# Two memory-key chunks taken in turns at the kernel's start, and a low-first first block in its feed-forward

## The chip, the cores and the metric

One core of a Trainium2 chip runs the whole program. The metric is the device time of one execution in microseconds (us). Five engines work side by side, each on its own instruction list: TensorE (PE in the profile; its weight loads are PEld), VectorE (DVE), ScalarE (ACT), GpSimd (POOL) and SyncE (SP, which here only issues transfers). They meet through semaphores.

## The reference

The input is `x` (256 rows by 2048), with a memory `mem` of the same size. The first block is two layers; each projects `x`, runs three kinds of attention, and mixes and normalises the result. The part of it that matters here is the third attention, whose keys and values come from the memory alone:

```python
kv = jnp.einsum('bmd,dn->bmn', mem, w_mem_kv)     # 256 x 2048 by 2048 x 1024, for each layer
k_mem, v_mem = jnp.split(kv, 2, axis=-1)
```

The second block ends in a feed-forward over `h`, normalised first:

```python
f = rms_norm(h, g_ffn_pre[l])
f = jnp.square(jax.nn.relu(f @ w_ff1[l])) @ w_ff2[l]     # 2048 -> 8192 -> 2048
h = h + rms_norm(f, g_ffn_post[l])
```

## The kernel before, in words

**Split products.** Each matrix product is made of three. A number is held as a high part (rounded to fp32r by ScalarE, a copy `high<-raw`) and a low part (what is left, `low = raw - high`, a VectorE subtraction). Activations lie in the same way in `yhl` (memory and mixed values) and `xhl` (the input of a layer). A product is high times high, high times low and low times high.

**Blocks.** Weights are read in 512 KB blocks through a ring of four buffers (`raw`, `high`, `low`). `plan` lists *chunks* (256 or 512 output columns) and numbers their blocks; that number is the order on every engine. A chunk of keys, queries or gates is "flipped": the weights are the stationary operand, a block holds four tiles of 128 input rows by 256 columns, and the chunk has four blocks. For a flipped block, `with_high` issues 8 matmuls of 512 columns (the high weights against high and low activations side by side), and `with_low` 8 matmuls of 256 columns (the low weights against the high activations). Of a chunk's four blocks the first and third take the high weights first, the second and fourth the low weights first. I write H3 and L3 for the high and low parts of block 3.

**What follows a chunk.** `acc` holds four PSUM banks, two for each of two chunks at work. When a flipped chunk is complete ScalarE copies its second half out (`cross_out`), VectorE adds that to the first (`fold`), and ScalarE copies the sum to its place (`copied_out`), which raises `kq_ready` for keys. A new chunk waits in `acc_released` for the one before the last. ScalarE's order is written by `slots`: it rounds block b, and then does the side work `mem_side(b - 3)`.

**The start.** Blocks 0 to 31 are of the memory: keys 0 and 1 of layer 0 (`("mk", 0, 0)` with blocks 0 to 3, `("mk", 0, 1)` with 4 to 7), then values (`mv`, blocks 8 to 15), and the same of layer 1. The memory arrives by rows in four column quarters; TensorE transposes it in eight units of four 128-square transposes (`mem_unit`, line 595), a quarter being two units. For each unit ScalarE writes the high part (line 910, `hi_ready`) and VectorE the low part (line 1273, `xt_ready`). A quarter covers the input rows of one flipped block, so block i of either chunk needs units 2i and 2i+1. SP issues memory quarter and weight block in turns; from block 4 on each weight transfer waits until the low part of the block four before is made (`low_taken`). When units 6 and 7 are transposed, GpSimd issues the four quarters of `x` into the buffer that held the memory, one for each two finished blocks.

**The feed-forward.** Its first two chunks `("f1", 0, 0)` and `("f1", 0, 1)` already run in turns, block by block, with units 0 and 1 transposed before them and 2 to 7 between them (lines 846 to 856). Ahead of them stand 36 matmuls that keep TensorE at work while the rows are normalised (`spin`, line 803). `xhl` is written by ScalarE (line 1191) and VectorE (line 1732).

Of the kernel before, what the change touches and what calls it, by code (L numbers as in the profile page):

```python
# [40 lines left out]
S = 256  # L41
# [23 lines left out]
CW = 512  # L65
# [28 lines left out]
def plan(a):  # L94

    by, chunk_at, accs = {}, {}, []

    def chunk(key, w, col, width=CW, flipped=False, nk=None, row0=0, kt0=0, kts=KT):
        nk = nk or 2 * CW // width
        c = by[key] = Chunk(key, w, col, width, nk, flipped, row0, kt0, kts // nk)  # L100
        if key[0] != "nar":
            c.acc = len(accs)
            accs.append(c)
        return c

    def place(c, i):
        g = len(chunk_at)
        c.blocks.append(g)
        chunk_at[g] = (c, c.order[i])

    def run(*chunks):

        for i in range(chunks[0].n):
            for c in chunks:
                place(c, i)

    def add(key, w, col, **k):
        run(chunk(key, w, col, **k))

    def flip(key, w, col):  # L120
        add(key, w, col, width=256, flipped=True)

    for l in range(DEPTH):
        for m in range(2):
            flip(("mk", l, m), a["w_mem_kv"][l], 256 * m)
        add(("mv", l), a["w_mem_kv"][l], HM * HD)
    for l in range(DEPTH):
        w = a["w_in"][l]
        add(("fv", l, 0), w, C_FV)
        add(("nar", l), w, C_IK, width=NAR, nk=8, flipped=True)  # L130
        for m in range(2):
            flip(("mg", l, m), w, C_MG + 256 * m)
        for m in range(3):
            flip(("fg", l, m), w, C_FG + 256 * m)
        for m in range(3):
            flip(("fq", l, m), w, C_FQ + 256 * m)
            flip(("fk", l, m), w, C_FK + 256 * m)
        add(("fv", l, 1), w, C_FV + CW, width=256)
        for m in range(2):
            flip(("mq", l, m), w, C_MQ + 256 * m)  # L140
        for m in range(4):
            flip(("iq", l, m), w, C_IQ + 256 * m)
        add(("dv", l, 0), w, C_DV)
        for m in range(3):
            flip(("dg", l, m), w, C_DG + 256 * m)
        for m in range(3):
            flip(("dq", l, m), w, C_DQ + 256 * m)
            flip(("dk", l, m), w, C_DK + 256 * m)
        add(("dv", l, 1), w, C_DV + CW, width=256)
        for n, (col, width) in enumerate(COLS):  # L150
            c = chunk(("o", l, n), a["w_out"][l], col, width=width)
            if n == 0:
                c.order = [0, 1, 2, 6, 7, 3, 4, 5]
            run(c)
    w = a["w_in_2"][0]
    for m in range(4):
        if m % 2 == 0:
            add(("v2", m // 2), w, 2048 + CW * (m // 2))
        flip(("val", m), w, 3072 + 256 * m)
        flip(("gt", m), w, 4096 + 256 * m)  # L160
    for m in range(4):
        flip(("q2", m), w, 256 * m)
        flip(("k2", m), w, 1024 + 256 * m)
    w = a["w_out_2"][0]
    oa0, oa1 = (chunk(("oa", n), w, CW * n, kts=6) for n in range(2))
    for c, i in ((oa0, 0), (oa0, 1), (oa1, 0), (oa0, 2), (oa1, 1), (oa1, 2)):
        place(c, i)
    for n in range(2, 4):
        add(("oa", n), w, CW * n, kts=6)
    for n, (col, width) in enumerate(COLS):  # L170
        add(("ob", n), w, col, width=width, nk=2, row0=768, kt0=6, kts=10)
    for q in range(NQ):
        f1 = [("f1", q, j) for j in range(8)]
        if q == 0:

            run(*[chunk(k, a["w_ff1_2"][0], D * q + 256 * j, width=256, flipped=True) for j, k in enumerate(f1[:2])])
        for j, k in enumerate(f1):
            if q or j >= 2:
                flip(k, a["w_ff1_2"][0], D * q + 256 * j)
        for n, (col, width) in enumerate(FCOLS):  # L180
            add(("f2", q, n), a["w_ff2_2"][0], col, width=width, row0=D * q)
    return by, chunk_at, accs
# [44 lines left out]
def build(nc, a, out):  # L227
    by, chunk_at, acc_users = plan(a)
    with ExitStack() as ctx:
# [258 lines left out]
        def _(pe):  # L488
# [110 lines left out]
            def operands_ready(c, i):  # L599

                k, first = c.name, c.nk * i // 2 + c.nk // 2
                if k[0] in ("mk", "mv"):
                    pe.wait_ge(xt_ready, first)
                elif k[0] == "fv" and k[2] == 0:
                    pe.wait_ge(hi_ready, 8 + 8 * k[1] + first)
                elif k == ("v2", 0):
                    pe.wait_ge(hi_ready, 24 + first)
                elif k in (("f1", 0, 0), ("f1", 0, 1)):
                    pe.wait_ge(xt_ready, 32 + first - (0 if i % 2 else 1))
                elif k[0] in ("o", "oa", "ob", "f2") and k[-1]:  # L610

                    pass
                elif k[0] == "o":

                    pe.wait_ge(yt_ready, 16 * k[1] + HF + HM + (2 * i - 4 if 3 <= i < 6 else 0))
                elif k[0] == "oa":
                    pe.wait_ge(yt_ready, 32 + 2 * i + 2)
                elif k[0] == "ob" and i == 0:
                    pe.wait_ge(yt_ready, 32 + H2)
                elif k[0] == "ob":  # L620
                    pe.wait_ge(ct_ready, i)
                elif k[0] == "f2":
                    pe.wait_ge(yt_ready, 40 + 8 * k[1] + i + 1)

            def weight_block(g, rows=(0, 1), between=None):
# [14 lines left out]
                wh, wl = part(high, g), part(low, g)  # L640
                tiles = [(t, c.kt0 + c.nk * i + t, s) for t in range(c.nk) for s in rows[:len(outs)]]

                xl_last = k[0] == "fv" and k[2] == 0 or k == ("v2", 0)

                def low_rows(stop):
# [7 lines left out]
                def with_high(start, stop):  # L653
                    pe.wait_ge(high_ready, g + 1)
                    for t, kt, s in tiles:
# [5 lines left out]
                        if k[0] == "nar":  # L661
                            pe.matmul(outs[s], wh[:, t, at], vh, start=first, stop=False)
                            ins = pe.matmul(outs[s], wh[:, t, at], vl, start=False, stop=last)
                        elif c.flipped:
                            vhl = both[:, :, kt, :] if both is not None else flat(xhl[:, kt])
                            ins = pe.matmul(acc[:, 2 * (c.acc % 2) + s, :], wh[:, t, at], vhl, start=first, stop=last)  # L666
                        elif xl_last:
                            pe.matmul(outs[s], vh[:, at], wh[:, t, :], start=first, stop=False)  # L668
                        else:
                            pe.matmul(outs[s], vh[:, at], wh[:, t, :], start=first, stop=False)  # L670
                            ins = pe.matmul(outs[s], vl[:, at], wh[:, t, :], start=False, stop=last)  # L671
                    return None if xl_last else ins

                def with_low(stop):
                    low_taken(pe, g)
                    for t, kt, s in tiles:
# [3 lines left out]
                        if k[0] == "nar":  # L680
                            ins = pe.matmul(outs[s], wl[:, t, at], vh, start=False, stop=last)
                        elif c.flipped:
                            ins = pe.matmul(acc[:, 2 * (c.acc % 2) + s, S:2 * S], wl[:, t, at], vh, start=False, stop=last)  # L683
                        else:
                            ins = pe.matmul(outs[s], vh[:, at], wl[:, t, :], start=False, stop=last)  # L685
                    return ins
# [1 line left out]
                if xl_last:  # L688
# [3 lines left out]
                    else:  # L692
                        with_high(i == 0, False)
                        with_low(False)
                    ins = low_rows(i == c.n - 1)
                elif c.blocks.index(g) % 2:
                    with_low(False)
                    if between:
# [113 lines left out]
            mem_unit(1)  # L812
            for b in range(LAYER0):

                for u in (2 * b + 2, 2 * b + 3):
                    if u < 8:
                        mem_unit(u)
                weight_block(b)
                if 8 <= b < 24 and b % 2 == 1:
                    u = (b - 8) // 2  # L820
# [78 lines left out]
        def _(act):  # L899
# [132 lines left out]

            for u in range(8):
                unit_high(("memT", u), yh[:, 2 * u:2 * u + 2, :])
                if u == 3:
                    act.wait_ge(high_ready, 1)
                if u % 2 and u > 1:
                    round_block(u // 2)

            def mem_side(b):  # L1040
                new, name = ends(b, "mk"), ends(b, "mv") or ends(b - 1, "mk")
                if new:
                    cross_out(new)
                if name:
                    copied_out(name)
                if 8 <= b < 24 and b % 2 == 1:
                    u = (b - 8) // 2
                    unit_high(("xT", u), xh[:, 2 * u:2 * u + 2, :])

            slots(round_block, mem_side, 0, LAYER0, 4)  # L1050
            last_sides(round_block, mem_side, 0, LAYER0)
            act.wait_ge(tables_landed, 32)

# [188 lines left out]
        def _(dve):  # L1242
# [135 lines left out]
            dve.tensor_copy(part(high, 0), part(raw, 0)).then_inc(high_ready, 1)  # L1378
            for u in range(8):
                unit_low(("memT", u), yh[:, 2 * u:2 * u + 2, :], yl[:, 2 * u:2 * u + 2, :], u + 1)  # L1380
                if u % 2:
                    low_block(u // 2)

            def mem_side(b):
                new = ends(b, "mk")
                if new:
                    fold(new)
                if 8 <= b < 24 and b % 2 == 1:
                    u = (b - 8) // 2
                    unit_low(("xT", u), xh[:, 2 * u:2 * u + 2, :], xl[:, 2 * u:2 * u + 2, :], 8 + u + 1)  # L1390

            slots(low_block, mem_side, 0, LAYER0, 4)
            last_sides(low_block, mem_side, 0, LAYER0)


# [399 lines left out]
        def _(sp):  # L1795
# [12 lines left out]
                    sp.dma_start(dst, rows[:, :, col:col + c.width]).then_inc(landed_in, 16)  # L1808

            for g in range(FF0 + NQ * FF_SLOTS):  # L1810
                if g < 4:

                    at = slice(CW * g, CW * g + CW)
                    sp.dma_start(x[:, :, at], mem_rows[:, :, at]).then_inc(mem_landed[g], 16)
                c, i = chunk_at[g]
                r0 = c.row0 + c.nk * P * i
                load(g, c.w[r0:r0 + c.nk * P, :].rearrange("(t p) n -> p t n", p=P), c.col)
# [95 lines left out]
```

## Time and profile before

| | us |
|---|---|
| median of 3 runs (2162.85 to 2164.39) | 2163.04 |
| the profiled execution, whole | 2165.2 |
| its span, first to last instruction | 2163.3 |
| TensorE busy | 2136.5 (99% of the span) |
| VectorE, ScalarE, GpSimd busy | 1292.2, 1103.4, 408.4 |
| TensorE on the chain that ended last | 95% |
| mean granted TensorE clock | 0.996 |

Busy time of TensorE counts matmuls whose ends are modelled, so the start of the next group is the better clock reading: from start to start is what a group costs. The chain is the work that ended last, followed back through what released it.

### The profile page before, as it was taken

The page shows a single profiled execution, that of the slowest core. Times are in us where ns is not written, and L with a number is a line of the kernel's source. Part 1 is how long each engine was busy: PE and PEld are TensorE (multiplying, and loading weights), DVE is VectorE, ACT ScalarE, POOL GpSimd, SP SyncE. Part 2 cuts the span into 40 slices and gives each one's busy share as a digit, 9 for nine tenths or more (in the row PEclk, how much of TensorE's full clock was granted, in tenths as well). Part 3 has the DMA queues.
Part 4 walks back from the last instruction along what each step waited for, and adds up shares of the span by engine and source line. Part 5 has one row for each costly group of instructions (what it writes and reads, how often), then busy time and mean ns, then how long its engine had stood idle before and what let it go on. Part 6 is the DMA issues. An engine that isn't in the chain of part 4 may idle for free.

```text
span 2163.3 us, 29418 instructions
## 1 busy us (share of the span) xinstructions
PE 2136.5 (99%) x11726; PEld 1852.6 (86%) x11726; DVE 1292.2 (60%) x1873; ACT 1103.4 (51%) x1535; POOL 408.4 (19%) x176
## 2 busy tenths in 40 slices
PE   8999999999999999999999999999999999999998
PEld 7888888888888898888888888888888888888886
DVE  5554438765576437856578677766545555555555
ACT  4444654554464554555455455646535534544543
POOL 0000333442000334343007876000000000000000
PEclk9999999999999999999999999999999999999999
DMA  8666555665666655665656654646666666666664
GB/s 277 195 182 191 164 151 163 179 171 172 191 189 189 170 156 156 176 175 172 189 178 202 190 179 147 214 137 195 190 193 191 189 193 193 188 192 194 186 194 146
DMA packets 324376, 394.65 MB, mean 182 GB/s; under 512 B 20321, under 2 KB 252385, under 8 KB 323473
## 3 DMA queue, kind: packets, MB, share of 16 engines
q1 hardware_dynamic: 322592, 383.20, 58.9%
q0 software_dynamic: 1648, 9.58, 1.2%
q8 instruction: 93, 1.52, 0.3%
q14 instruction: 43, 0.34, 0.0%
HBM read 390.63 MB, written 2.10 MB: 182 GB/s over the span
## 4 chain that ended last, share of the span: by engine, by line
PE 95%; DVE 2%; ACT 1%; issue 1%; DMA 0%; SPq 0%; DVEq 0%; ACTq 0%
PE acc L666 34%; PE acc L683 18%; PE acc L685 13%; PE acc L670 12%; PE acc L671 12%; PE acc L668 1%; PE acc L649 1%; PE tb L595 1%; ACT high L905 1%; PE obank L769 1%; PE tb L747 1%; PE sbank L737 1%; PE sbank L795 1%; DVE low L482 0%; DMA x_nat<-in_mem 0%
## 5 line engine op out<-in xcount | busy, mean ns | idle before, releaser
L905 ACT ACTIVATE high<-raw 128x1024 fp32r<-128x1024 f32 (+1 forms) x728 | 761.8, 1050 | 772.9 <-PE acc L666 200.9
L482 DVE TENSOR_TENSOR low<-raw,high 128x1024 fp32r<-128x1024 f32 (+1 forms) x569 | 702.9, 1237 | 610.1 <-ACT high L905 607.0
L666 PE MATMUL acc<-xhl,high 128*128 128x512 f32 x3200 | 769.2, 392 | 1.2 <-issue 1.2
L666 PEld LDWEIGHTS acc<-xhl,high 128*128 128x128 f32 x3200 | 588.1, 189 | 115.4 <-issue 2.0
L482 POOL TENSOR_TENSOR low<-raw,high 128x1024 fp32r<-128x1024 f32 x160 | 400.8, 2510 | 713.4 <-ACT high L905 713.2
L683 PE MATMUL acc<-xhl,low 128*128 128x256 f32 x3200 | 435.8, 286 | 1.0 <-DVE xhl L1732 0.7
L683 PEld LDWEIGHTS acc<-xhl,low 128*128 128x128 f32 x3200 | 414.3, 191 | 16.9 <-DVE xhl L1732 1.1
L670 PE MATMUL acc<-high,yhl 128*128 128x512 f32 (+1 forms) x1044 | 384.1, 374 | 0.1
L671 PE MATMUL acc<-high,yhl 128*128 128x512 f32 (+1 forms) x1044 | 382.9, 373 | 0.0
L685 PE MATMUL acc<-low,yhl 128*128 128x512 f32 (+1 forms) x1044 | 244.5, 375 | 0.2
L670 PEld LDWEIGHTS acc<-high,yhl 128*128 128x128 f32 x1044 | 197.4, 189 | 34.9 <-DVE work L1588 0.5
L671 PEld LDWEIGHTS acc<-high,yhl 128*128 128x128 f32 x1044 | 197.3, 189 | 34.4
L685 PEld LDWEIGHTS acc<-low,yhl 128*128 128x128 f32 x1044 | 185.2, 189 | 34.4 <-DVE yhl L1364 1.0
L1263 DVE TENSOR_TENSOR acc<-acc,cross 128x512 f32<-128x512 f32 x103 | 71.5, 694 | 58.1 <-ACT cross L925 58.0
L1625 DVE SCALAR_TENSOR_TENSOR tb<-work,params,tb 128x256 f32<-128x256 f32 x232 | 93.5, 480 | 0.0
L937 ACT ACTIVATE sc<-sc,small 128x128 f32<-128x128 f32 x64 | 28.7, 448 | 98.7 <-DVE small L1339 98.7
L685 PE MATMUL acc<-low,xhl 128*128 128x512 f32 (+1 forms) x320 | 71.0, 355 | 0.0
L670 PE MATMUL acc<-high,xhl 128*128 128x256 f32 (+1 forms) x224 | 69.1, 331 | 0.0
L671 PE MATMUL acc<-high,xhl 128*128 128x256 f32 (+1 forms) x224 | 68.6, 329 | 0.0
L925 ACT ACTIVATE cross<-acc 128x512 f32<-128x512 f32 x104 | 60.4, 581 | 2.0 <-PE acc L666 2.0
L685 PEld LDWEIGHTS acc<-low,xhl 128*128 128x128 f32 x320 | 51.8, 189 | 8.6 <-issue 1.3
L670 PEld LDWEIGHTS acc<-high,xhl 128*128 128x128 f32 x224 | 42.5, 190 | 4.8 <-issue 0.7
(218 smaller groups left out, 1342.9 us busy)
## 6 DMA issues: line engine op xcount, KB each, us to landing
raw<-in_w_in SPq DMA_DIRECT2D x336, 512.0 KB, 3.7
raw<-in_w_ff SPq DMA_DIRECT2D x256, 512.0 KB, 4.4
raw<-in_w_out SPq DMA_DIRECT2D x91, 512.0 KB, 4.5
raw<-in_w_mem_kv SPq DMA_DIRECT2D x32, 512.0 KB, 5.2
raw<-in_w_out SPq DMA_DIRECT2D x10, 256.0 KB, 2.7
x_nat<-in_mem SPq DMA_DIRECT2D x4, 512.0 KB, 8.4
x_nat<-in_x POOLq DMA_DIRECT2D x4, 512.0 KB, 6.5
yf<-in_ln_gain POOLq DMA_DIRECT2D x2, 1024.0 KB, 5.2
```

What stands on the lines that cost most here:

```text
L482: eng.tensor_tensor(part(low, g), part(raw, g), part(high, g).bitcast(F32), ALU.subtract).then_inc(ready, 1)
L595: ins = pe.transpose(t[:, dt * S + s * P:dt * S + s * P + P], src[:, s, first + dt * P:first + dt * P + P], ident)
L666: ins = pe.matmul(acc[:, 2 * (c.acc % 2) + s, :], wh[:, t, at], vhl, start=first, stop=last)
L670: pe.matmul(outs[s], vh[:, at], wh[:, t, :], start=first, stop=False)
L671: ins = pe.matmul(outs[s], vl[:, at], wh[:, t, :], start=False, stop=last)
L683: ins = pe.matmul(acc[:, 2 * (c.acc % 2) + s, S:2 * S], wl[:, t, at], vh, start=False, stop=last)
L685: ins = pe.matmul(outs[s], vh[:, at], wl[:, t, :], start=False, stop=last)
L905: act.activation(part(high, g), part(raw, g), ACT.Copy).then_inc(high_ready, 1)
L925: act.activation(cross, crosses(c), ACT.Copy).then_inc(cross_ready, 1)
L937: ins = act.activation(sc[:, j % 2, s, 0:n], src, ACT.Exp, bias=nmx[:, r:r + 1], accum_out=rs[:, r:r + 1])
L1263: dve.tensor_tensor(out, accs(c), cross, ALU.add).then_inc(folded, 1)
L1625: ins = dve.scalar_tensor_tensor(out=cv[:, ct, :] if tap == TAPS - 1 else sums_at, in0=src, scalar=w, in1=sums_at, op0=ALU.mult, op1=ALU.add)
```

## The change

Three things are edited, and no arithmetic is removed.

1. **Memory keys in turns.** Blocks 0, 2, 4, 6 now belong to `("mk", 0, 0)` and 1, 3, 5, 7 to `("mk", 0, 1)`. Only units 0 and 1 stand ahead of block 0; units 2 and 3, 4 and 5, 6 and 7 stand ahead of blocks 1, 3 and 5. SP issues two weight blocks between memory quarters. ScalarE and VectorE make blocks 1, then 2 and 3, then 4 and 5 behind the units, and the later ones from block 6 in `slots`. Since both chunks end within one block of each other, `cross_out` and `fold` of the first are put at side step 6 and its `copied_out` at step 7.
2. **Transfers.** A memory quarter goes out ahead of blocks 0, 2, 4 and 6 (before: 0, 1, 2 and 3).
3. **Feed-forward block 0.** The low weights go first. They need only the high activations (`hi_ready`), waited for unit by unit. The first tile's high matmuls are each cut into two of 256 columns, as the low matmul has started that bank.

```diff
@@ plan
-        for m in range(2):
+        run(*[chunk(("mk", 0, m), a["w_mem_kv"][0], 256 * m, width=256, flipped=True) for m in range(2 * (l == 0))])
+        for m in range(2 * l):
             flip(("mk", l, m), a["w_mem_kv"][l], 256 * m)
@@ weight_block, with_high
+                            if crossed and t == 0:
+                                bank = acc[:, 2 * (c.acc % 2) + s, :]
+                                pe.matmul(bank[:, 0:S], wh[:, t, at], vh, start=False, stop=False)
+                                pe.matmul(bank[:, S:2 * S], wh[:, t, at], vl, start=False, stop=False)
+                                continue
@@ weight_block, with_low
+                            if crossed and s == 0 and t in (0, 2):
+                                pe.wait_ge(hi_ready, 32 + t // 2 + 1)
@@ weight_block
+                elif crossed:
+                    with_low(False)
+                    pe.wait_ge(xt_ready, 33)
+                    ins = with_high(False, False)
@@ TensorE, memory blocks
-                for u in (2 * b + 2, 2 * b + 3):
-                    if u < 8:
-                        mem_unit(u)
+                for u in {1: (2, 3), 3: (4, 5), 5: (6, 7)}.get(b, ()):
+                    mem_unit(u)
@@ ScalarE
-                if u == 3:
+                if u == 1:
                     act.wait_ge(high_ready, 1)
-                if u % 2 and u > 1:
-                    round_block(u // 2)
+                for g in {1: (1,), 3: (2, 3), 5: (4, 5)}.get(u, ()):
+                    round_block(g)
...
-                if new:
+                if new and b != 7:
                     cross_out(new)
-                if name:
+                if b == 6:
+                    cross_out(("mk", 0, 0))
+                if b == 7:
+                    copied_out(("mk", 0, 0))
+                if name and b != 8:
                     copied_out(name)
...
-            slots(round_block, mem_side, 0, LAYER0, 4)
+            slots(round_block, mem_side, 0, LAYER0, 6)
@@ VectorE: low_block and fold at the same places
@@ SP
-                if g < 4:
+                if g in (0, 2, 4, 6):
```

TensorE at the kernel's start, before: units 1, 2 and 3, block 0, and the first transposes of unit 4 (`tb<-consts,x_nat` is a transpose, line 666 the high part, line 683 the low part).

```order
L595 MATMUL tb<-consts,x_nat 128x128 [waits mem_landed0]
L595 MATMUL tb<-consts,x_nat 128x128 x3
L595 MATMUL tb<-consts,x_nat 128x128 [waits xt_ready,mem_landed1]
L595 MATMUL tb<-consts,x_nat 128x128 x3
L595 MATMUL tb<-consts,x_nat 128x128 [waits xt_ready,mem_landed1]
L595 MATMUL tb<-consts,x_nat 128x128 x3
L666 MATMUL acc<-yhl,high 128x512 [waits high_ready,xt_ready]
L666 MATMUL acc<-yhl,high 128x512 x7
L683 MATMUL acc<-yhl,low 128x256 [waits low_ready]
L683 MATMUL acc<-yhl,low 128x256 x7
L595 MATMUL tb<-consts,x_nat 128x128 [waits xt_ready,mem_landed2]
L595 MATMUL tb<-consts,x_nat 128x128 x3
```

The same place in the changed kernel (lines 596, 676 and 695).

```order
L596 MATMUL tb<-consts,x_nat 128x128 [waits mem_landed0]
L596 MATMUL tb<-consts,x_nat 128x128 x3
L676 MATMUL acc<-yhl,high 128x512 [waits high_ready,xt_ready]
L676 MATMUL acc<-yhl,high 128x512 x7
L695 MATMUL acc<-yhl,low 128x256 [waits low_ready]
L695 MATMUL acc<-yhl,low 128x256 x7
L596 MATMUL tb<-consts,x_nat 128x128 [waits xt_ready,mem_landed1]
L596 MATMUL tb<-consts,x_nat 128x128 x3
L596 MATMUL tb<-consts,x_nat 128x128 [waits xt_ready,mem_landed1]
L596 MATMUL tb<-consts,x_nat 128x128 x3
L676 MATMUL acc<-yhl,high 128x512 [waits high_ready,xt_ready]
L676 MATMUL acc<-yhl,high 128x512 x7
```

Units 2 and 3 moved from ahead of block 0 to behind it, and H1 follows them where units 4 and 5 stood.

ScalarE at the start, before: units 6 and 7, the roundings of blocks 3 to 7, the cross copy of the first key chunk, block 8, and that chunk's copy out.

```order
L910 ACTIVATE yhl<-tb 128x512 [waits t_full0]
L910 ACTIVATE yhl<-tb 128x512 [waits t_full1]
L905 ACTIVATE high<-raw 128x1024 [waits raw_landed3]
L905 ACTIVATE high<-raw 128x1024 [waits block_used,raw_landed0]
L905 ACTIVATE high<-raw 128x1024 [waits block_used,raw_landed1]
L905 ACTIVATE high<-raw 128x1024 [waits block_used,raw_landed2]
L905 ACTIVATE high<-raw 128x1024 [waits block_used,raw_landed3]
L925 ACTIVATE cross<-acc 128x512 [waits block_used]
L905 ACTIVATE high<-raw 128x1024 [waits block_used,raw_landed0]
L1024 ACTIVATE work<-acc 128x512 [waits folded]
```

The same of the changed kernel: units 6 and 7, the roundings of blocks 6 to 9, cross copy, block 10, copy out, block 11, cross copy of the second chunk.

```order
L926 ACTIVATE yhl<-tb 128x512 [waits t_full0]
L926 ACTIVATE yhl<-tb 128x512 [waits t_full1]
L921 ACTIVATE high<-raw 128x1024 [waits block_used,raw_landed2]
L921 ACTIVATE high<-raw 128x1024 [waits block_used,raw_landed3]
L921 ACTIVATE high<-raw 128x1024 [waits block_used,raw_landed0]
L921 ACTIVATE high<-raw 128x1024 [waits block_used,raw_landed1]
L941 ACTIVATE cross<-acc 128x512 [waits block_used]
L921 ACTIVATE high<-raw 128x1024 [waits block_used,raw_landed2]
L1040 ACTIVATE work<-acc 128x512 [waits folded]
L921 ACTIVATE high<-raw 128x1024 [waits block_used,raw_landed3]
L941 ACTIVATE cross<-acc 128x512 [waits folded,block_used]
```

The roundings of blocks 4 and 5 moved ahead of units 6 and 7. The copy out of the first key chunk moved from behind the rounding of block 8 to behind that of block 10.

TensorE at the feed-forward's start, before: unit 1, and then block 0 (high, low).

```order
L595 MATMUL tb<-consts,x_nat 128x128 [waits pt_ready,norm_ready]
L595 MATMUL tb<-consts,x_nat 128x128 x3
L666 MATMUL acc<-xhl,high 128x512 [waits high_ready,xt_ready,sum_ready]
L666 MATMUL acc<-xhl,high 128x512 x3
L666 MATMUL acc<-xhl,high 128x512 [waits xt_ready]
L666 MATMUL acc<-xhl,high 128x512 x3
L683 MATMUL acc<-xhl,low 128x256 [waits low_ready]
L683 MATMUL acc<-xhl,low 128x256 x7
```

The same place in the changed kernel (line 695 low; 672, 673 and 676 high).

```order
L596 MATMUL tb<-consts,x_nat 128x128 [waits pt_ready,norm_ready]
L596 MATMUL tb<-consts,x_nat 128x128 x3
L695 MATMUL acc<-xhl,low 128x256 [waits hi_ready,low_ready,sum_ready]
L695 MATMUL acc<-xhl,low 128x256 x3
L695 MATMUL acc<-xhl,low 128x256 [waits hi_ready]
L695 MATMUL acc<-xhl,low 128x256 x3
L672 MATMUL acc<-xhl,high 128x256 [waits high_ready,xt_ready]
L673 MATMUL acc<-xhl,high 128x256
L672 MATMUL acc<-xhl,high 128x256
L673 MATMUL acc<-xhl,high 128x256
L676 MATMUL acc<-xhl,high 128x512 x2
L676 MATMUL acc<-xhl,high 128x512 [waits xt_ready]
L676 MATMUL acc<-xhl,high 128x512 x3
```

The low matmuls came ahead of the high ones, wait for `hi_ready` alone, and four more matmuls of 256 columns stand where there were two of 512.

## Rows read from the trace of the kernel before

**Rows 1.** Page, part 1: busy us, share of the span, instructions.

```profile
PE 2136.5 (99%) x11726; PEld 1852.6 (86%) x11726; DVE 1292.2 (60%) x1873; ACT 1103.4 (51%) x1535; POOL 408.4 (19%) x176
```

**Rows 2.** Waits of TensorE, whole kernel: us in total, times, longest.

```profile
PE tb L595 <- DMA x_nat<-in_mem: 7.8, 2, 7.0
PE sbank L876 <- DVE work L1633: 2.7, 1, 2.7
```

**Rows 3.** Timeline of TensorE, start: start us, us, work, idle before.

```profile
9.76 1.94 PE L595 MATMUL tb<-consts,x_nat 128*128 128x128 f32 x8 [0.83 <-DMA x_nat<-in_mem]
11.35 3.29 PE L666 MATMUL acc<-yhl,high 128*128 128x512 f32 x8
14.47 1.12 PE L683 MATMUL acc<-yhl,low 128*128 128x256 f32 x8
15.43 1.03 PE L595 MATMUL tb<-consts,x_nat 128*128 128x128 f32 x8
16.22 1.20 PE L683 MATMUL acc<-yhl,low 128*128 128x256 f32 x8
17.25 2.01 PE L666 MATMUL acc<-yhl,high 128*128 128x512 f32 x8
19.10 1.04 PE L595 MATMUL tb<-consts,x_nat 128*128 128x128 f32 x8
...
23.18 1.18 PE L683 MATMUL acc<-yhl,low 128*128 128x256 f32 x8 [0.24 <-DVE low L482]
...
37.17 0.39 PE L670 MATMUL acc<-high,yhl 128*128 128x512 f32 x1
```

**Rows 4.** Timeline of ScalarE, end of the first key chunk.

```profile
28.83 1.06 ACT L905 ACTIVATE high<-raw 128x1024 fp32r<-128x1024 f32 x1 [4.22 <-DMA raw<-in_w_mem_kv]
29.80 0.58 ACT L925 ACTIVATE cross<-acc 128x512 f32<-128x512 f32 x1
...
31.79 0.60 ACT L1024 ACTIVATE work<-acc 128x512 f32<-128x512 f32 x1 [0.47 <-DVE acc L1263]
```

**Rows 5.** Timeline of VectorE, start.

```profile
8.93 1.43 DVE L1273 TENSOR_TENSOR yhl<-tb,yhl 128x512 fp32r<-128x512 f32 x2
...
18.13 1.23 DVE L482 TENSOR_TENSOR low<-raw,high 128x1024 fp32r<-128x1024 f32 x1
```

**Rows 6.** Transfers issued from 19 to 21 us: times, size, us to landing.

```profile
raw<-in_w_mem_kv SPq DMA_DIRECT2D x1, 512.0 KB, 3.4
```

**Rows 7.** Transfers issued from 26.6 to 30 us.

```profile
raw<-in_w_mem_kv SPq DMA_DIRECT2D x1, 512.0 KB, 7.6
```

**Rows 8.** Transfers issued from 30 to 32 us.

```profile
raw<-in_w_mem_kv SPq DMA_DIRECT2D x1, 512.0 KB, 5.6
```

**Rows 9.** Windows of the start: stretch, busy, granted clock, DMA share, GB/s.

```profile
7.00:11.35 4.35, 3.52 (x17) 3.12 (x17) 2.98 (x4) 1.67 (x3) 0.00 (x0) 1.00 1.06 376
```

**Rows 10.** Timeline at the feed-forward's start, three engines.

```profile
1441.97 1.45 PE L595 MATMUL tb<-consts,x_nat 128*128 128x128 f32 x8 [1.05 <-DVE x_nat L1607]
1442.66 1.63 ACT L1191 ACTIVATE xhl<-tb,params 128x256 fp32r<-128x256 f32 x4 [1.50 <-PE tb L595]
1443.60 1.67 DVE L1732 SCALAR_TENSOR_TENSOR xhl<-tb,params,xhl 128x256 fp32r<-128x256 f32 x4 [0.90 <-ACT xhl L1191]
1444.58 3.45 PE L666 MATMUL acc<-xhl,high 128*128 128x512 f32 x8 [1.16 <-issue]
...
1447.87 1.11 PE L683 MATMUL acc<-xhl,low 128*128 128x256 f32 x8
1448.81 1.04 PE L595 MATMUL tb<-consts,x_nat 128*128 128x128 f32 x8
```

**Rows 11.** Windows: stretch, busy of PE, PEld, DVE, ACT, POOL, granted clock.

```profile
1443.90:1444.30 0.40, 0.00 (x0) 0.00 (x0) 0.40 (x2) 0.39 (x2) 0.00 (x0) 0.77 0.00 0
...
1447.20:1447.60 0.40, 0.40 (x2) 0.31 (x1) 0.40 (x1) 0.00 (x0) 0.00 (x0) 0.59 0.00 0
```

**Rows 12.** Windows of TensorE alone: stretch, busy, granted clock, DMA share, GB/s.

```profile
1341.00:1342.00 1.00, 0.00 (x0) 0.86 0.30 117
```

More of the change, by code:

```diff
@@ L111, in run @@
     def run(*chunks):
-        for i in range(chunks[0].n):
+        for i in range(chunks[0].n if chunks else 0):
             for c in chunks:
@@ L607, in operands_ready @@
                     pe.wait_ge(hi_ready, 24 + first)
+                elif k == ("f1", 0, 0) and i == 0:
+                    pass
                 elif k in (("f1", 0, 0), ("f1", 0, 1)):
@@ L641, in weight_block @@
                 tiles = [(t, c.kt0 + c.nk * i + t, s) for t in range(c.nk) for s in rows[:len(outs)]]
+                crossed = k == ("f1", 0, 0) and i == 0
                 xl_last = k[0] == "fv" and k[2] == 0 or k == ("v2", 0)
@@ L682, in with_low @@
                         elif c.flipped:
-                            ins = pe.matmul(acc[:, 2 * (c.acc % 2) + s, S:2 * S], wl[:, t, at], vh, start=False, stop=last)
+                            if crossed and s == 0 and t in (0, 2):
+                                pe.wait_ge(hi_ready, 32 + t // 2 + 1)
+                            ins = pe.matmul(acc[:, 2 * (c.acc % 2) + s, S:2 * S], wl[:, t, at], vh,
+                                            start=crossed and t == 0, stop=last)
                         else:
@@ L1380, in _ @@
                 unit_low(("memT", u), yh[:, 2 * u:2 * u + 2, :], yl[:, 2 * u:2 * u + 2, :], u + 1)
-                if u % 2:
-                    low_block(u // 2)
+                for g in {1: (0, 1), 3: (2, 3), 5: (4, 5)}.get(u, ()):
+                    low_block(g)
             def mem_side(b):
                 new = ends(b, "mk")
-                if new:
+                if new and b != 7:
                     fold(new)
+                if b == 6:
+                    fold(("mk", 0, 0))
                 if 8 <= b < 24 and b % 2 == 1:
@@ L1390, in mem_side @@
                     unit_low(("xT", u), xh[:, 2 * u:2 * u + 2, :], xl[:, 2 * u:2 * u + 2, :], 8 + u + 1)
-            slots(low_block, mem_side, 0, LAYER0, 4)
+            slots(low_block, mem_side, 0, LAYER0, 6)
             last_sides(low_block, mem_side, 0, LAYER0)
@@ L1810, in _ @@
             for g in range(FF0 + NQ * FF_SLOTS):
-                if g < 4:
-                    at = slice(CW * g, CW * g + CW)
-                    sp.dma_start(x[:, :, at], mem_rows[:, :, at]).then_inc(mem_landed[g], 16)
+                if g in (0, 2, 4, 6):
+                    at = slice(CW * (g // 2), CW * (g // 2) + CW)
+                    sp.dma_start(x[:, :, at], mem_rows[:, :, at]).then_inc(mem_landed[g // 2], 16)
                 c, i = chunk_at[g]
```

## The prediction

> **What bounds the kernel now.** I read the page's busy shares first: TensorE is busy for 99% of the span [rows 1], so time can come only from what TensorE waits for or does at a slower pace. The table of its waits is next [rows 2]: 7.8 us in all for memory quarters, most of it before any work exists, and then a single 2.7 us far from this change. A change here moves a few microseconds of 2163, and everything between the two edited places is TensorE work back to back, so a microsecond lost or won at either place should reach the end nearly whole.
>
> Then I read the timeline of the start, by start times [rows 3]. Units 2 and 3 wait 0.83 us for the second memory quarter and run from 9.76 to 11.35, 1.59 us. H0 runs from 11.35 to 14.47, 3.12 us; H1 takes 1.85 (17.25 to 19.10). So until about 14.1 TensorE works at half its later pace. Low parts take 0.96 (14.47 to 15.43) or 1.03 ahead of a high part (16.22 to 17.25); two units take 0.79 at full pace. There is one more stall, 0.24, and values (block 8) begin at 37.17.
>
> **Start, first part: the order.** H0 needs the low activations of unit 1. VectorE makes the two low units from 8.93 to 10.36 [rows 5], so H0 can start at 10.4, 0.95 earlier, now that no transposes stand ahead. But 8.93 to 10.4 is then idle, where 1.59 us of transposing lay, and they are owed later. If the pace rises at the same 14.1, eight high matmuls at half pace (512 columns, 0.427 us each) end at 13.8; the low ones, partly slow, at 14.9. That is where units 2 and 3 start; before, units 4 and 5 started at 15.43 with 2 and 3 already done. So 0.53 is won and 0.79 is to be paid: 0.26 behind.
>
> The stall rule changes too. From the start of two units to the low weights rounded behind them takes 15.43 to 18.13 + 1.23 = 3.93 us [rows 3, 5], for ScalarE and VectorE do their units first. L2 needs low block 2, ready at 14.9 + 3.93 = 18.8; TensorE gets there at 14.9 + 0.79 + 1.85 + 0.96 = 18.5: a wait of 0.3. From 18.8: L2 and H2 to 21.7; units 4, 5; L3, H3, H4, L4 (6.5 with the units) to 28.2. Blocks 4 and 5 are rounded ahead of their need. Units 6 and 7 start at 28.2; block 6 is rounded behind them, low at 32.1, while TensorE arrives at 28.2 + 0.79 + 1.85 + 0.96 = 31.8: again 0.3. L6, H6, L7, H7 (5.8) end at 37.9. Against 37.17 this part costs 0.7. Its lower bound is a gain of 0.5: if the pace rises as much earlier as H0 starts earlier, all of this shifts by about 1.0, and 0.2 more by luck in the two waits. Its upper bound is 1.2, each wait at 0.5.
>
> **Start, second part: block 8's new wait.** Block 8 takes the banks of key chunk 0, so it waits for that chunk's copy out. Before, chunk 0 ended four blocks earlier and the copy at 31.79 to 32.39 [rows 4] had 4.8 us to spare. Now chunk 0 ends with H6 at 35.0, and one block (2.9 us) is left for cross copy 0.58, fold, and copy 0.60 [rows 4]. That would fit, but ScalarE has the rounding of block 10 in between (second pair of rows from the order), and it waits for block 10's transfer. SP issues that transfer when low block 6 is made, at 32.1. With landing time L, rounding 1.06, copy 0.60 and hand-overs of 0.1, block 8 may start at 32.1 + L + 1.75, against 37.9: it waits L - 4.05. Behind the stuck ScalarE instruction stand the copy out, rounding 11 and the second cross copy; TensorE waits for the first, the rest have the whole of block 8, which is longer.
>
> L is the disputed price. A transfer alone took 3.4 [rows 6]; issued beside a quarter of `x` it took 7.6 [rows 7] and 5.6 [rows 8]. In the changed kernel units 6 and 7 end at 29, and GpSimd has three quarters of `x` ready to go at once (blocks 2, 4 and 6 are or soon will be used), at about 30 to 32, just ahead of block 10. I take 5.6, the nearer of the crowded rows in what is in flight: a wait of 1.55. Bounds: nothing (3.4) and 3.55 (7.6).
>
> For one transfer the Trainium skill, "DMA: Bandwidth & Descriptors", section "Anatomy of one DMA", gives about 2.0 us plus bytes over 436 GB/s (a fit for GpSimd's path), an estimate of 3.2 us for 512 KB; by it block 8 would not wait. The trace agrees for the transfer alone and not for the crowded ones. The skill's front page, "Trainium Kernel Development and Optimization", section "Key Constraints", says that all issuing queues share the same 16 engines, which fits the crowded rows.
>
> **Transfers otherwise.** Memory quarter 2 goes behind one more weight block, which makes it land at some 11.1 instead of 9.7 (512 KB at 376 GB/s take 1.4 us [rows 9]); it is needed at 14.9. The last quarter waits for low block 1 (12.7) and is needed at 28.2. Both cost nothing; with that cover gone they would cost the 1.4 of one transfer.
>
> **Feed-forward block 0.** The transposes end at 1443.42; H0 waits until 1444.58 for low activations (VectorE from 1443.60, four in 1.67, two needed) [rows 10]. The high activations are ready earlier: ScalarE from 1442.66, four in 1.63, so unit 0 by 1443.5, unit 1 by 1444.3. The granted clock falls in the idle gap: mean 0.77 over 1443.9 to 1444.3 puts the fall at 1444.12, mean 0.59 over 1447.2 to 1447.6 puts the rise at 1447.53 [rows 11], from the 2.4 to the 1.2 GHz level and back. Now four low matmuls run from 1443.55 at 0.12 each to 1444.03, four at the lower level (0.21 each) from 1444.3 to 1445.2, then the high ones: 5.5 until 1447.53, 2.5 at 0.23 after it, 0.06 for two extra ones (bounds: nothing and 0.24, their full length). Units 2 and 3 start at 1448.2 in place of 1448.81: a gain of 0.6. Lower bound nothing, should the fall come sooner; upper below. Later stalls there ride on the units' own start and shift along.
>
> **Sum.** +0.7 + 1.55 - 0.6 = +1.65. The profiled execution (2165.2, its span 2163.3 and 1.9 around it) would be 2166.9; it lies 2.2 over the median of the runs, so I forecast 2164.7 for the median. A measurement of this kernel tells about 0.2%, 4.3 us, from no change, so this is no change.
>
> **Rivals.**
> A. *The clock stays up at the feed-forward.* The gap it fell in is now half filled with matmuls. Then low work ends at 1444.8 and high at 1446.8 or little later: a gain of 1.9 instead of 0.6. Total +0.35 with block 8's wait, 2163.4; without it 2161.8. For it: the added work lies wholly in the gap that ended in the fall. Against: it is only 0.5 us before 1444.12. The skill's "TensorE: Matmul & The Clock Gate", "Part 4: PE-mode transpose", says that transposes don't count as activity; by it the low matmuls are the first counted work since `spin`, which speaks for A, and for an earlier rise at the start.
> B. *Block 10 lands in 4 us or less.* No wait at block 8, total +0.1, 2163.1. For it: 3.4 us alone. Against: the `x` quarters.
> C. *Slower beyond doubt.* The wait at block 8 is 3.55 (L of 7.6), and TensorE's clock falls in it, as it had after the 2.7 us wait at 1341 (mean 0.86 over 1341 to 1342) [rows 2, 12]. At the lower level eight high matmuls cost 3.29 for 1.85 [rows 3, 10], so some 1.5 more: 0.7 + 3.55 + 1.5 - 0.6 = +5.15, 2168.2. It decides once L passes about 6.8.
> D. *Faster by over 0.2%.* It would need 4.3 us, more than all waits named here that the edit touches.
>
> **How the numbers follow.** Forecast 0.45, A 0.30, B 0.17, C 0.06, D 0.02. The range 2162.0 to 2167.0 runs from A without the wait to the forecast with most of the upper bound of L, and leaves out C and the outer part of the rest. Faster by over 0.2%: D, 0.02; slower: C, 0.06; the rest, 0.92, lies within.
>
> **What would show it.** H0 starts at 10.4; stalls of 0.3 ahead of L2 and L6, put down to VectorE's low block; block 8 starts near 39.5 and waits for ScalarE's copy out, with ScalarE's rounding ahead of it waiting for a weight transfer. If block 8 starts without a wait, the second part is wrong. If it starts before 37.2, the first is too. At the feed-forward the gap behind the transposes is under 0.3 us, and the granted clock tells A from the forecast. A change in any stretch between 150 and 1300 us would mean that I missed the place.

## The result: slower by 0.23%

| | median us | runs |
|---|---|---|
| before | 2163.67 (2162.65 to 2164.56) | 12 |
| changed | 2168.48 (2167.42 to 2169.73) | 12 |

The ratio is 1.0023, with a 95% interval of 1.0015 to 1.0031. That is 4.8 us slower, outside my range (2162.0 to 2167.0), and within 0.3 us of what I had given rival C, "slower beyond doubt", with a chance of 0.06.

**The profile after, at the start.** This is TensorE's timeline of the changed kernel (start, duration, work, idle before), to be read against [rows 3].

```profile
6.26 1.94 PE L596 MATMUL tb<-consts,x_nat 128*128 128x128 f32 x8 [6.26 <-DMA x_nat<-in_mem]
9.69 3.78 PE L676 MATMUL acc<-yhl,high 128*128 128x512 f32 x8 [1.48 <-DVE yhl L1293]
13.27 1.45 PE L695 MATMUL acc<-yhl,low 128*128 128x256 f32 x8
14.56 1.04 PE L596 MATMUL tb<-consts,x_nat 128*128 128x128 f32 x8
...
18.63 1.19 PE L695 MATMUL acc<-yhl,low 128*128 128x256 f32 x8 [0.24 <-DVE low L483]
...
32.02 1.19 PE L695 MATMUL acc<-yhl,low 128*128 128x256 f32 x8 [0.26 <-DVE low L483]
...
35.84 2.00 PE L676 MATMUL acc<-yhl,high 128*128 128x512 f32 x8
41.36 0.80 PE L680 MATMUL acc<-high,yhl 128*128 128x512 f32 x1 [3.52 <-ACT work L1040]
```

The two stalls ahead of L2 and L6 are there, and then the wait of block 8: 3.52 us for `work`, the copy out of key chunk 0 (line 1040). The idle time in brackets counts from the modelled end of the last matmul, so it is a little short. From start to start, L1 took 1.34 us where an unhindered low part takes 0.96, so the stalls cost 0.38 and 0.41 us for the 0.3 each predicted, and block 8's wait 3.68 (41.36, less 35.84 + 1.84 for H7). Before, block 8 followed without a wait. The first memory quarter landed 0.7 us sooner than in the first profile of before (over all profiles of this document, the first transpose starts between 5.90 and 6.99); so I measure from the first transpose. Block 8 begins 35.10 us after it (41.36 - 6.26); before, 30.18 (37.17 - 6.99).

ScalarE's timeline shows who held that copy, against [rows 4].

```profile
29.55 3.90 ACT L921 ACTIVATE high<-raw 128x1024 fp32r<-128x1024 f32 x4
35.08 0.60 ACT L941 ACTIVATE cross<-acc 128x512 f32<-128x512 f32 x1 [1.63 <-PE acc L676]
39.77 1.06 ACT L921 ACTIVATE high<-raw 128x1024 fp32r<-128x1024 f32 x1 [4.09 <-DMA raw<-in_w_mem_kv]
40.73 0.58 ACT L1040 ACTIVATE work<-acc 128x512 f32<-128x512 f32 x1
```

The cross copy ends at 35.68 and VectorE's fold follows by 36.4. Then ScalarE stands 4.09 us in front of the rounding of block 10, for its transfer, and the copy is behind it. The list of transfers issued from 30.5 to 32.5 us (times, size, us to landing), and the step of the chain of work that spans it:

```profile
x_nat<-in_x POOLq DMA_DIRECT2D x2, 512.0 KB, 6.3
raw<-in_w_mem_kv SPq DMA_DIRECT2D x1, 512.0 KB, 7.8
...
31.90 7.85 DMA raw<-in_w_mem_kv
```

Issued at 31.9, as predicted, it took 7.8 us where I had taken 5.6, the row of the transfer issued at 30 to 32 in the kernel before [rows 8]. The other row's 7.6 [rows 7] is near in size, but its crowd was another one (see the point on block 8's wait below).

The third piece is TensorE's clock. These are windows of TensorE (stretch, busy, granted clock, DMA share, GB/s).

```profile
40.00:41.00 1.00, 0.00 (x0) 1.00 1.06 410
41.00:42.00 1.00, 0.64 (x2) 0.64 1.06 410
42.00:43.00 1.00, 1.00 (x4) 0.50 1.06 399
43.00:44.00 1.00, 1.00 (x4) 0.50 0.88 281
44.00:45.00 1.00, 1.00 (x4) 0.66 0.99 379
```

The engine idled from 37.8; the granted clock fell from the 2.4 to the 1.2 GHz level at about 41.3. The deficits from 41 to 45 (0.36, 0.50, 0.50, 0.34) add up to 1.7 us, and block 8's high matmuls, which took 1.82 us in the kernel before, took 3.48. The next transposes are a mark behind the fall: they follow block 8's start by 5.45 us in the kernel before and by 7.16 here. These are their rows, before and changed:

```profile
42.62 0.60 PE L595 MATMUL tb<-consts,x_nat 128*128 128x128 f32 x4
```

```profile
48.52 0.60 PE L596 MATMUL tb<-consts,x_nat 128*128 128x128 f32 x4
```

**At the feed-forward** the edit does more than predicted in this execution, against [rows 10]:

```profile
1446.90 1.45 PE L596 MATMUL tb<-consts,x_nat 128*128 128x128 f32 x8 [0.86 <-DVE x_nat L1629]
1448.58 1.44 PE L695 MATMUL acc<-xhl,low 128*128 128x256 f32 x8 [0.23 <-ACT xhl L1211]
...
1451.74 1.03 PE L596 MATMUL tb<-consts,x_nat 128*128 128x128 f32 x8
```

The gap behind the transposes is 0.23 (1.16 before), the clock stays up, and units 2 and 3 start 4.84 us after units 0 and 1, where it was 6.84. The spans differ by only 2.9 us (2166.2 and 2163.3) because the first profile of before was an unlucky one: a late first landing (0.7), a fall of the clock here, and 0.9 more behind the wait at 1341 (99.62 us from its end to units 0 and 1 of the feed-forward, 98.71 in the changed kernel).

### The profile page after: what moved, and what is told of

It is laid out like the page before. It is cut to its first block, busy times and chain, and to the rows that moved or that the text cites. A ratio compares the mean times of both kernels' runs of the same rounds, so it can differ in the third digit from the quotient of the medians.

```text
span 2166.2 us, 29423 instructions
## 1 busy us (share of the span) xinstructions
PE 2136.2 (99%) x11728; PEld 1851.5 (85%) x11728; DVE 1292.3 (60%) x1873; ACT 1103.1 (51%) x1535; POOL 408.3 (19%) x176
## 4 chain that ended last, share of the span: by engine, by line
PE 94%; DVE 2%; ACT 2%; DMA 1%; issue 1%; SPq 0%; DVEq 0%; ACTq 0%
PE acc L676 34%; PE acc L695 18%; PE acc L698 12%; PE acc L680 11%; PE acc L681 11%; PE acc L678 1%; PE acc L654 1%; ACT high L921 1%; PE tb L596 1%; DMA raw<-in_w_mem_kv 1%; PE obank L786 1%; PE tb L764 1%; PE sbank L754 1%; PE sbank L812 1%; DVE low L483 1%
```

## The experiments

Medians are given as differences from the kernel before that was timed beside each, since its own median moved between 2162.83 and 2163.26 (2163.67 in the result above). Shares of the 4.8 us are therefore good to a few tenths.

**1. The feed-forward edit alone** (`e1`: before, with only the `crossed` lines of the diff, and without the wait that `operands_ready` writes ahead of this block; one piece is shown).

```diff
...
+                elif crossed:
+                    with_low(False)
+                    pe.wait_ge(xt_ready, 33)
+                    ins = with_high(False, False)
...
```

> The kernel before with the feed-forward edit alone. Theory (the edit helps by starting the low matmuls in the gap): 0.6 to 2.0 us faster than before, 2163.67 to about 2162.4; in the profile under 0.3 us of gap behind the transposes, and units 2 and 3 start 4.8 to 6.2 us after units 0 and 1 (6.84 before). It is 2.0 where the granted clock stays up. Rival (the edit gives nothing, since the later waits for the units' activations take it back): within 0.3 us of before.

Measured: 2161.63 against 2162.83, -1.2 us, ratio 0.9993 (0.9984 to 1.0002). Units 2 and 3 follow 4.83 us behind units 0 and 1. It agrees with the theory, though the interval reaches no change. The mean granted clock that every run records bears on the second half of the theory. Of the 76 runs of the kernel before in the experiments 16 have a mean of 0.997 or less (the rest 0.998), and where both kinds were timed together those are slower by 1.0 to 1.3 us in the median. Of the 88 runs of kernels with this edit and without an idle wait at block 8 (`e1`, `e3` to `e9`) only 2 have 0.997 or less. So the edit also goes with fewer falls, but such a mean does not say where in the kernel the clock fell.

**2. The keys in turns alone** (`e2`: the changed kernel with `crossed = False` and the old wait).

```diff
-                crossed = k == ("f1", 0, 0) and i == 0
+                crossed = False
```

> The changed kernel without its feed-forward edit. Theory (all of the loss comes from the start): slower than before by the 4.8 us of the changed kernel plus what the feed-forward edit gives, 5.4 to 6.8 us, some 2169.7. Rival (the loss is partly in the feed-forward): at or below the changed kernel's 2168.48.

Measured: 2169.27, +6.4 us, ratio 1.0030 (1.0019 to 1.0042). The loss is all in the start: without the feed-forward edit it is larger, not smaller. Block 8's wait was 4.2 us here, and the clock stayed at its lower level until 47, twice as long. It also holds a price that the first profile hid: without the edit but with the clock up, the feed-forward's two pairs of units stand 5.48 us apart.

```profile
1448.10 1.45 PE L596 MATMUL tb<-consts,x_nat 128*128 128x128 f32 x8 [0.82 <-DVE x_nat L1628]
...
1453.58 1.04 PE L596 MATMUL tb<-consts,x_nat 128*128 128x128 f32 x8
```

**3. The copy ahead of the rounding** (`e3`).

```diff
                 if b == 6:
                     cross_out(("mk", 0, 0))
-                if b == 7:
                     copied_out(("mk", 0, 0))
```

> The changed kernel, in which ScalarE copies key chunk 0 out before it rounds block 10. Theory (block 8 waits only because that copy stands behind a rounding that waits for a transfer): the 3.5 us wait goes to under 0.5, the granted clock does not fall there, and 3.5 + 1.6 = 5.1 us come back: 2163.4. Rival 1 (the wait only moves to block 8's own high or low part, or to block 10, since the transfers are late): at most 2 us come back. Rival 2 (the order of the first blocks is the loss): under 1 us comes back.

Measured: +0.3 us (2163.14), ratio 0.9999 (0.9990 to 1.0007), so 4.5 of the 4.8 us came back, for 5.1 expected, and the granted clock does not fall here. This is ScalarE, and then TensorE, of this kernel:

```profile
37.14 0.60 ACT L1040 ACTIVATE work<-acc 128x512 f32<-128x512 f32 x1 [0.77 <-DVE acc L1282]
39.99 1.06 ACT L921 ACTIVATE high<-raw 128x1024 fp32r<-128x1024 f32 x1 [2.25 <-DMA raw<-in_w_mem_kv]
```

```profile
36.53 2.00 PE L676 MATMUL acc<-yhl,high 128*128 128x512 f32 x8
38.37 0.39 PE L680 MATMUL acc<-high,yhl 128*128 128x512 f32 x1
```

The transfer is as late as ever, and ScalarE still waits for it, but nobody waits for ScalarE. Both rivals fall: the wait did not move elsewhere, and the order of the first blocks is not the loss. It still costs about 1 us (see below), which the gain at the feed-forward hides in this median.

**4. The quarters of x later** (`e4`).

```diff
-                pool.wait_ge(block_used, 2 * c + 2)
+                pool.wait_ge(block_used, 2 * c + 8)
...
-            pool.wait_ge(block_used, 12)
+            pool.wait_ge(block_used, 14)
```

The second pair moves the tables that follow `x` on the same queue behind it.

> The changed kernel, in which GpSimd issues the four quarters of x six finished blocks later (8, 10, 12, 14 in place of 2, 4, 6, 8). Theory (block 10's transfer takes 7.8 us because three quarters of x are in flight): it lands in 3.4 to 4.5 us, block 8's wait goes from 3.5 to 0.5 or less, and 4 to 5 us come back: 2163.5 to 2164.5. Rival (the weight transfers crowd each other, x has little part): landing stays over 6 us and at most 2 us come back.

Measured: +1.6 us (2164.46), ratio 1.0008 (0.9999 to 1.0017); 3.2 us came back, for 4 to 5 expected. The same transfer of block 10, now without `x` beside it (issued from 30.5 to 32.5), and ScalarE's rounding of it, without a wait:

```profile
raw<-in_w_mem_kv SPq DMA_DIRECT2D x1, 512.0 KB, 3.7
```

```profile
36.00 1.06 ACT L921 ACTIVATE high<-raw 128x1024 fp32r<-128x1024 f32 x1
36.97 0.58 ACT L1040 ACTIVATE work<-acc 128x512 f32<-128x512 f32 x1
```

So the quarters of `x` made 3.7 us into 7.8 for this transfer. The rival holds for the next ones: weight blocks 11, 12 and 13 (issued from 33 to 36) took 6.5 us in the median with no `x` in flight until 38.9, for 8.3 in the changed kernel.

What is missing to experiment 3 has its own row, a wait for `x` itself, which now comes late (waits of TensorE, 38 to 60 us):

```profile
PE tb L596 <- DMA x_nat<-in_x: 1.4, 1, 1.4
```

**5. One block more rounded ahead** (`e5`; VectorE's low parts in the same way).

```diff
-                for g in {1: (1,), 3: (2, 3), 5: (4, 5)}.get(u, ()):
+                for g in {1: (1, 2), 3: (3, 4), 5: (5, 6)}.get(u, ()):
...
-            slots(round_block, mem_side, 0, LAYER0, 6)
+            slots(round_block, mem_side, 0, LAYER0, 7)
...
```

> The changed kernel, in which ScalarE and VectorE round one block more ahead of each pair of units (blocks 1 and 2, 3 and 4, 5 and 6), so that low block 6 is made some 5 us earlier and block 10's transfer is issued before the quarters of x. Theory (block 8 waits because that transfer goes out late, at 31.9, into a crowd): block 10 lands by 36, the 3.5 us wait is under 0.5, the two stalls of 0.25 go as well, and 5 to 5.5 us come back, to 2.0 below the copy-first kernel's neighbourhood: 2162.5 to 2163. Rival (the transfer's lateness is not its issue but the number of transfers in flight): the wait stays over 1.5 us.

Measured: -0.7 us (2162.45 against 2163.18), ratio 0.9994 (0.9985 to 1.0003). Block 10's transfer goes out at 26.7, ahead of the quarters of `x` (from 29.7), and takes 4.6 us; its rounding runs at 35.16 unhindered, and no stall is left between blocks 0 and 8.

```profile
34.67 0.60 ACT L941 ACTIVATE cross<-acc 128x512 f32<-128x512 f32 x1 [1.68 <-PE acc L676]
35.16 1.05 ACT L921 ACTIVATE high<-raw 128x1024 fp32r<-128x1024 f32 x1
36.11 0.59 ACT L1040 ACTIVATE work<-acc 128x512 f32<-128x512 f32 x1
```

**6. Both mends** (`e6`: the edits of experiments 3 and 5).

> The changed kernel with both mends, one block more rounded ahead and key chunk 0 copied out before block 10 is rounded. Theory: with no stall left between blocks 0 and 8, block 8 starts 30.6 us after the first transpose or a little later (30.18 before), what is left being the order of the first blocks: 0.3 to 1.5 us slower than the kernel with the feed-forward edit alone (2161.63), so 2162 to 2163. Rival (the interleaving itself wins once its stalls are gone, as it was built to): at or below 2161.6.

Measured: -1.4 us (2161.79), ratio 0.9993 (0.9984 to 1.0002). Block 8 starts 30.96 us after the first transpose, 0.8 later than in `e1` (30.17), yet the median stands about as far below before's as `e1`'s (-1.2). I expected the keys in turns to be 0.3 to 1.5 slower. One profile of each can't tell: in the six profiles with the changed kernel's start (`e2`, `e3`, `e4`, `e9` and the changed kernel twice) the last key matmul ended 30.8 to 32.2 us after the first transpose, by how long the first matmuls ran at half pace. The fairest pair is experiment 8 (before's order, 2161.21), timed beside this one and 0.6 us faster, too little to tell. So it is open whether the turns cost anything once their stalls are gone, and a win for them isn't shown.

**7. Units 2 and 3 ahead of block 0 again** (`e7`: both mends, keys in turns).

```diff
+            mem_unit(2)
+            mem_unit(3)
             for b in range(LAYER0):
-                for u in {1: (2, 3), 3: (4, 5), 5: (6, 7)}.get(b, ()):
+                for u in {3: (4, 5), 5: (6, 7)}.get(b, ()):
...
-                if g in (0, 2, 4, 6):
+                if g in (0, 1, 4, 6):
```

> The kernel with both mends, and units 2 and 3 transposed ahead of block 0 again (memory quarter 1 issued ahead of weight block 1), the key chunks still in turns. Theory (transposing them in the idle stretch at half pace is free, owing them for later costs 0.8 less what H0's earlier start brings): block 8 starts 0.3 to 0.8 us sooner than in the kernel with both mends. Rival (H0's earlier start brings as much as the transposes cost): no difference within 0.2 us.

Measured: -1.6 us (2161.62), ratio 0.9991 (0.9982 to 0.9999). Block 8 starts 30.80 us after the first transpose, 0.16 sooner than in experiment 6, and the median is 0.17 lower. That fits the rival: what H0's earlier start brings and what the owed transposes cost nearly cancel. It isn't shown beyond that, since profiles of one start differ by more.

**8. Before's order, block 3 rounded ahead of units 6 and 7, and the feed-forward edit** (`e8`; ScalarE shown, VectorE in the same way).

```diff
-                if u % 2 and u > 1:
-                    round_block(u // 2)
+                for g in {3: (1,), 5: (2, 3)}.get(u, ()):
+                    round_block(g)
...
```

> The kernel before with the feed-forward edit, and block 3 rounded ahead of units 6 and 7. Theory: the 0.26 us stall ahead of L3 goes and nothing else changes: 0.2 to 0.3 us faster than the feed-forward edit alone, 2161.4. Rival (the weight transfers issued sooner crowd the first quarter of x and give it back): no difference.

Measured: -2.0 us (2161.21 against 2163.18), ratio 0.9991 (0.9982 to 0.9999). The stall ahead of L3 is gone and block 8 starts 29.66 us after the first transpose, 0.5 sooner than in `e1`, for 0.2 to 0.3 expected. L2 and L3, up to the start of H3, take 1.92 us here and 2.39 in `e1`, so the stall that its row puts at 0.26 cost 0.47 from start to start. It has the lowest median of all that ran, and beats both kernels, before's narrowly; against `e7` the runs can't tell.

**9. Matmuls in the wait** (`e9`).

```diff
+                if b == 8:
+                    for _ in range(24):
+                        pe.matmul(sbank[:, 0:S], yh[:, 0, 0:P], yh[:, 0, :], start=True, stop=True)
```

> The changed kernel with 24 matmuls of 256 columns, whose result nobody reads, ahead of block 8. They lie in the wait for the copy out (2.9 of its 3.5 us) and leave the wait's end where it is. Theory (the wait costs twice: its 3.5 us, and about 1.6 more because the granted clock falls in it and block 8's first matmuls run at the 1.2 GHz level): block 8 still starts some 35 us after the first transpose, the granted clock stays at 1.00, and 1.5 us come back, 2168.5 to about 2167. Rival (the clock's fall is independent of the idle stretch, or the matmuls push block 8 later): no gain, or slower.

Measured: +3.8 us (2167.07 against 2163.26), ratio 1.0018 (1.0009 to 1.0027): 1.0 us of the 4.8 came back, for 1.5 expected. The interval overlaps the changed kernel's, so the profile has to show it. TensorE's timeline, and two windows:

```profile
38.48 3.03 PE L836 MATMUL sbank<-yhl 128*128 128x256 f32 x24
41.71 0.50 PE L680 MATMUL acc<-high,yhl 128*128 128x512 f32 x1 [0.19 <-ACT work L1043]
```

```profile
40.00:41.00 1.00, 1.00 (x11) 1.00 1.04 404
...
42.00:43.00 1.00, 1.00 (x6) 1.00 1.06 410
```

Block 8 starts 34.94 us after the first transpose (35.10 without the matmuls), but its matmuls follow each other at 0.23 us, the granted clock stays at 1.00, and the next transposes follow its start by 5.60 us in place of 7.16. The other runs agree: their mean granted clock is 0.998 or 0.999 in all 11, and was 0.997 in all 12 of the changed kernel. So the fall comes with the idle stretch, by these means it came in every run, and it is a price of its own beside the wait.

**10 and 11. Both kernels profiled again.**

> The kernel before, profiled once more, to see how its marks vary from one execution to the next. Theory: the first memory quarter lands between 5.9 and 7.0 us, units 2 and 3 of the feed-forward start 6.84 us after units 0 and 1 where the granted clock falls in the gap, and about 5.5 where it does not; block 8 starts 30.2 us after the first transpose. Rival: the clock falls there in every execution, as a feature of the kernel.

> The changed kernel, profiled once more. Theory: the wait at block 8 is there again, 3.4 to 4.3 us long (it was 3.5, and 4.2 without the feed-forward edit), and the granted clock falls in it. Rival: the wait varies with chance by more than 1 us, or the clock stays up in some executions.

Before (2163.18): the clock stayed up at the feed-forward, and the pairs of units are 5.49 us apart; so the fall in [rows 11] does not come in every execution. Changed (2171.31, above all 12 runs of the result): the wait and the fall are there again, and larger. Its wait row, windows of two us each, and the next transposes:

```profile
PE acc L680 <- ACT work L1040: 4.2, 1, 4.2
```

```profile
41.00:43.00 2.00, 1.45 (x4) 0.50 0.99 377
43.00:45.00 2.00, 2.00 (x6) 0.50 0.85 283
45.00:47.00 2.00, 2.00 (x6) 0.50 0.70 232
47.00:49.00 2.00, 2.00 (x10) 0.97 0.18 70
```

```profile
49.71 0.60 PE L596 MATMUL tb<-consts,x_nat 128*128 128x128 f32 x4
```

The deficits from 39 to 49 add up to 3.4 us, twice those of the first execution. But part of them lay in the wait itself, where they cost nothing: block 8 started at 41.55, and the transposes followed 8.16 us later (8.10 in `e2`), against 5.45 without a fall. So this fall cost 2.7 us, and the first one 1.7. All three profiles in which TensorE idles in this wait (the changed kernel twice, `e2`) show the fall. This execution's feed-forward was slower too: its units 0 and 1 came after a wait of 1.80 us (0.86 in the first), the clock fell there, and the pairs are 5.88 apart.

## Why the prediction was wrong, point by point

- **The order of the first blocks: right in kind, a little small.** Predicted 0.7. The changed kernel was done with H7 at 37.68, 31.42 us after the first transpose: 1.2 more than the first profile of before (30.18) and 0.75 more than the second (30.67). The stalls took 0.38 and 0.41 for 0.3 each. The time at half pace was longer than assumed: H0 and L0 took 4.87 us from 9.69 to 14.56, predicted 4.5. The pace rose at about 14 us, as I had assumed, but the first transpose had come 0.7 sooner.
- **Block 8's wait: right in mechanism, mis-sized; this is the step that failed.** The place and the chain were right. The transfer went out at 31.9 for 32.1, with the first landing 0.7 sooner, so 0.5 late against the first transpose; the end of H7 is late by as much, and the two cancel in the wait. The landing time L was taken as 5.6, from the row called "the nearer of the crowded rows in what is in flight" [rows 8], and the wait as 1.55. L measured 7.8, and 8.5 and 8.6 in two other executions (experiments 11 and 2); by the forecast's own rule, L - 4.05, that gives 3.75, and the wait measured 3.52 (3.68 from start to start). Neither row had this crowd. Before, the transfer of 5.6 us (issued at 31.18) had one weight block and one quarter of `x` in flight. That of [rows 7] (26.46) had three weight blocks (issued at 23.06, 24.19 and 25.33), and a quarter of `x` issued beside it (26.52). Here two quarters of `x` were in flight, the third joined 0.16 us later, and three weight blocks followed within 3.4 us. The prediction had counted the three quarters and still took the row with one. Experiment 4 shows that `x` makes the difference (3.7 without it).
- **The clock's fall in that wait** is the term that the sum put at nothing; it stood only in rival C. I tied it to L above 6.8, and gave L above that too little chance. It measured 1.7 us in the first profile and 2.7 in two others, and by the runs' mean clocks it came in all 12 runs. Experiment 9 shows it apart from the wait. The 2.7 us wait at 1341 was fair warning: the clock fell in it, or within 1.0 us behind it, in 11 of the 13 profiles. In the first profile of before it fell at 1341.71, before that wait ended at 1342.35, and not after it as rival C has it.
- **The feed-forward: right.** Predicted 0.6. With the clock up on both sides it is 5.48 - 4.83 = 0.65; where the edit also saves a fall, up to 2.0. That fall was seen in one of three profiles without the edit and in one of ten with it, too few to call the second effect shown; the runs' mean clocks (16 of 76 against 2 of 88) speak for it. Experiment 1 has 1.2 for the whole.
- **The sum.** The second profile of before (2163.18) and the first of the changed kernel (2168.12) are the pair nearest to the medians. Block 8 starts 4.0 us later (41.36 for 37.37): 0.75 for the order, 3.68 for the wait, less 0.44 for an earlier first landing. The clock's fall adds 1.7 and the feed-forward gives 0.65 back. That makes 5.0, the two spans differ by 4.9, and the medians by 4.8. By experiment 3, wait and clock together are 4.5 of it. The forecast of +1.65 had the wait 2.1 short and the fall's 1.7 not at all.
- **Rival C** had every term near: 0.7, 3.55, 1.5 and -0.6. Its 2168.2 for the measured 2168.48 is no luck, the chance of 0.06 was the mistake.
- **The range.** Its upper end, 2167.0, covered the upper bound of L (2163.04 + 0.7 + 3.55 - 0.6 = 2166.7) but not the clock's 1.5 on top. In this kernel the wait and the clock's fall are not two chances, the one brings the other; so the end with L of 7.6 was 2168.2, and the range should have held it.

## What to carry to other kernels

When two accumulations are taken in turns, both end together and the next one needs the first one's banks at once: look for what stands between its last matmul and its copy out on the copying engine, and put no instruction there that waits for a transfer. A transfer's price is that of its hour, so ask what the edit lets start in the same microseconds, on other queues too. And where a row shows TensorE's clock falling in a wait (here one of 2.7 us), a wait as long or longer is to be priced with the fall, not as one case or the other.

## What was not expected of the hardware

One 512 KB weight transfer, issued at the same point of the program, took 3.7 us with no quarter of `x` in flight (`e4`) and 7.4 to 8.6 with them (the changed kernel twice, `e2`, `e3`, `e9`). While it was under way the 16 DMA engines were 98% busy and moved 329 GB/s in the changed kernel, for 56% and 180 GB/s in `e4`. A fall of the granted clock in the same wait cost 1.7 us in one execution of the changed kernel and 2.7 in another (from block 8's start to the next transposes), so the price of one wait varies by 1.0 us from run to run.
